# The depthwise convolutions of three token blocks on TensorE, beside the first gathers of layer 1

### Which function is being tuned?

```python
def conformer_conv(h, pw1_w, pw1_b, dw_w, dw_b, ln_g, ln_b, pw2_w, pw2_b):
    a, g = jnp.split(h @ pw1_w + pw1_b, 2, axis=-1)
    z = a * jax.nn.sigmoid(g)
    pad = CONV_WIDTH // 2                      # CONV_WIDTH = 31
    z = lax.conv_general_dilated(z, dw_w[:, None, :], window_strides=(1,), padding=[(pad, pad)], ...,
                                 feature_group_count=D_MODEL) + dw_b
    z = jax.nn.silu(layer_norm(z, ln_g, ln_b))
    return z @ pw2_w + pw2_b
...
for l in range(DEPTH):
...
    x = x + g1 * y                             # y: attention (l = 0) or conformer_conv (l = 1)
    x = x + g2 * peer_ffn(modulate(x, sh2, sc2), peer_wq[l], peer_keys[l], peer_down[l], peer_up[l])
...
def peer_ffn(h, wq, keys, w_down, w_up):       # blocks of 128 tokens
...
        idx = ...                              # top 16 of 16 x 16 candidates for each of 8 heads
        act = jax.nn.gelu(jnp.einsum('nhkd,nd->nhk', w_down[idx], xb), approximate=False)
        return jnp.einsum('nhk,nhkd->nd', g * act, w_up[idx])
```

### What was edited?

Blocks 1, 2 and 3 no longer have the stage `conv`; block 0 keeps it, in layer 0's last gathers. One new stage `wide`, beside the gathers of block 0 of layer 1, does the taps of the three blocks: VectorE makes 31 diagonal matrices for each of eight channel tiles, up to four in one instruction, into a ring of six; TensorE multiplies each with 384 shifted tokens and adds in PSUM; ScalarE copies the eight sums out with the bias. Three stages `smooth` (transposes, layer norm, silu) and the three projections follow beside the same gathers, so that beside blocks 1 and 2 only the norm and selection of the next block are left.

```diff
+TAP_SETS = [(lo, min(lo + 4, TAPS)) for lo in range(0, TAPS, 4)]
+WIDE_GROUPS = KD * len(TAP_SETS)
+WIDE_LEAD = 4
+WIDE_RING = 6
...
+    def wide(self, first, last):
+
+        s = Stage("wide", first=first, last=last, cost=(1.8,) * (WIDE_GROUPS + WIDE_LEAD))
...
+    def smooth(self, wide, b):
+
+        s = Stage("smooth", b=b, cost=(2, 1.5, 2.5, 2.5))
...
-    def pointwise_and_odd(pair, b):
+    def pointwise_and_wide(pair):
         stages = pointwise(pair)
         row = p.gate_row(1, G2)
-        conv = p.conv(b)
-        both = written(stages | {"v": conv}, POINTWISE_WITH_CONV, SHARED)
-        return both + alone(row) + alone(conv, PAD) + alone(p.project(b, "odd")) + ffn_prep(1, b)
+        wide = p.wide(1, NB)
+        order = written(stages, POINTWISE, SHARED) + alone(row) + alone(wide)
+        for b in range(1, NB):
+            order += alone(p.smooth(wide, b)) + alone(p.project(b, "odd", wide=True))
+        return order + ffn_prep(1, 1)
...
-    p.beside(1, 0, [lambda: pointwise_and_odd(2, 1)])
-    p.beside(1, 1, [lambda: odd(2)])
-    p.beside(1, 2, [lambda: odd(3)])
+    p.beside(1, 0, [lambda: pointwise_and_wide(2)])
+    p.beside(1, 1, [lambda: ffn_prep(1, 2)])
+    p.beside(1, 2, [lambda: ffn_prep(1, 3)])
...
# VectorE
+            def wide(s):
+                for i in range(WIDE_GROUPS + WIDE_LEAD):
+                    if i < WIDE_GROUPS:
+                        k, (lo, hi) = i // len(TAP_SETS), TAP_SETS[i % len(TAP_SETS)]
+                        n = hi - lo
+                        if i >= WIDE_RING:
+
+                            dve.wait_ge(diags_used, i - WIDE_RING + 1)
+                        dve.tensor_tensor(wide_diag[:, i % WIDE_RING, 0:n, :], ident[:, None, :].to_broadcast([P, n, P]),
+                                          taps[:, k, lo:hi, None].to_broadcast([P, n, P]), ALU.mult).then_inc(diags_made, 1)
+                    yield
...
# TensorE
+            def wide(s):
+                pe.wait_ge(S["z_ready"], s.z)
+                for i in range(WIDE_GROUPS + WIDE_LEAD):
+                    if i >= WIDE_LEAD:
+                        k, q = divmod(i - WIDE_LEAD, len(TAP_SETS))
+                        t = s.out[k]
+                        pe.wait_ge(diags_made, i - WIDE_LEAD + 1)
+                        if q == 0:
+                            claim(t)
+                        lo, hi = TAP_SETS[q]
+                        for w in range(lo, hi):
+                            ins = pe.matmul(psum[:, t.bank, 0:(s.last - s.first) * P], wide_diag[:, (i - WIDE_LEAD) % WIDE_RING, w - lo, :],
+                                            z_t[:, k, w + s.first * P:w + s.last * P], start=w == 0, stop=w == TAPS - 1)
+                        ins.then_inc(diags_used, 1)
+                    yield
+
+            def smooth(s):
+                pe.wait_ge(S["acc_ready"], s.acc)
+                claim(s.there)
+                for k in range(KD):
+                    ins = pe.transpose(psum[:, s.there.bank, k * P:(k + 1) * P], wide_acc[:, k, s.at * P:(s.at + 1) * P], ident[:])
+                ins.then_inc(full[s.there.bank], 1)
+                yield
+                yield
+                yield
+                pe.wait_ge(S["cn_ready"], s.cn + 1)
+                turn(s.back, wide_cn, KD)
+                yield
```

More of the change, by code:

```diff
@@ L315, in attend, with project @@
         return s
-    def project(self, b, which):
-        s = Stage("project", b=b, which=which, cost=(1, 1.3, 1.3, 1.5, 1.3, 2.5) if which == "even" else (2.5, 1.3, 1.3, 2.5))
+    def project(self, b, which, wide=False):
+        s = Stage("project", b=b, which=which, name="wide" if wide else None, cost=(1, 1.3, 1.3, 1.5, 1.3, 2.5) if which == "even" else (2.5, 1.3, 1.3, 2.5))
         s.rows = self.so_far("row_ready")
@@ L351, in conv_in @@
         s.z = self.take("z_ready", 2)
+        return s
+    def wide(self, first, last):
+        s = Stage("wide", first=first, last=last, cost=(1.8,) * (WIDE_GROUPS + WIDE_LEAD))
+        s.z = self.so_far("z_ready")
+        s.out = [self.tile(0) for _ in range(KD)]
+        for k in range(KD):
+            s.claim(WIDE_LEAD + k * len(TAP_SETS), s.out[k])
+        s.acc = self.take("acc_ready", KD)
+        return s
+    def smooth(self, wide, b):
+        s = Stage("smooth", b=b, cost=(2, 1.5, 2.5, 2.5))
+        s.at, s.acc = b - wide.first, wide.acc + KD
+        s.there, s.back = self.tile(), self.tile()
+        s.claim(0, s.there)
+        s.claim(3, s.back)
+        s.var = self.take("var_ready")
+        s.std = self.take("std_ready")
+        s.cn = self.take("cn_ready")
+        s.left = self.take("left_ready")
         return s
@@ L485 @@
 """
-POINTWISE_WITH_CONV = """
-n0 v0 n1 v1 n2 v2 m0 v3 m1 v4 m2 v5 c0 v6 c1 c2 v7 c3 c4 v8 c5 c6 v9 c7 c8 v10 c9 c10 v11 c11 c12 v12 c13 c14 v13 c15 v14
-"""
+POINTWISE = "n0 n1 n2 m0 m1 m2 c0 c1 c2 c3 c4 c5 c6 c7 c8 c9 c10 c11 c12 c13 c14 c15"
 def written(stages, words, share=1.0):
@@ L714, in trunk_kernel @@
         cn_t = at(7168, 1024).rearrange("p (k n) -> p k n", k=KD)
+        wide_diag = at(1024, WIDE_RING * 4 * P).rearrange("p (r w n) -> p r w n", r=WIDE_RING, w=4)
+        wide_acc = at(4096, 3072).rearrange("p (k n) -> p k n", k=KD)
+        wide_cn = at(1024, 1024)
+        wide_cn_t = at(2048, 1024).rearrange("p (k n) -> p k n", k=KD)
         params = sem("params_landed")
@@ L729, in trunk_kernel @@
         S = {n: sem(n) for n in (
-            "raw_ready", "even_ready", "odd_ready", "half_ready", "mixed_ready",
+            "acc_ready", "raw_ready", "even_ready", "odd_ready", "half_ready", "mixed_ready",
             "std_ready", "h_ready", "ht_ready", "h2_ready", "row_ready", "mod_ready", "qk_copied", "qk_summed", "qk_rotated",
@@ L740, in trunk_kernel @@
         taps_done = sem("taps_done")
+        diags_made, diags_used = sem("diags_made"), sem("diags_used")
         stored = sem("stored")
@@ L1093, in conv, with silu @@
                 yield
+                silu(s, cn_t)
+                yield
+            def wide(s):
+                for i in range(WIDE_GROUPS + WIDE_LEAD):
+                    k, q = divmod(i - WIDE_LEAD, len(TAP_SETS))
+                    if i >= WIDE_LEAD and q == len(TAP_SETS) - 1:
+                        t = s.out[k]
+                        n = (s.last - s.first) * P
+                        act.wait_ge(diags_used, i - WIDE_LEAD + 1)
+                        step(act.activation(wide_acc[:, k, :], tile_ap(t, n), ACT.Identity, bias=conv_par[:, 0, k:k + 1]))
+                        act.sem_inc(free[t.bank], 1)
+                        act.sem_inc(S["acc_ready"], 1)
+                    yield
+            def smooth(s):
+                yield
+                act.wait_ge(S["var_ready"], s.var + 1)
+                signal("std_ready", act.activation(std_v[:], meanvar[:, 1:2], ACT.Sqrt, bias=eps[:]))
+                yield
+                yield
+                silu(s, wide_cn_t)
+                yield
+            def silu(s, dst):
                 t = s.back
@@ L1096, in conv @@
                 for k in range(KD):
-                    ins = act.activation(cn_t[:, k, :], tile_ap(t, 1024)[:, k * P:(k + 1) * P], ACT.Silu,
+                    ins = act.activation(dst[:, k, :], tile_ap(t, 1024)[:, k * P:(k + 1) * P], ACT.Silu,
                                          bias=conv_par[:, 2, k:k + 1], scale=conv_par[:, 1, k:k + 1])
@@ L1101, in conv @@
                 act.sem_inc(S["left_ready"], 1)
-                yield
             def select(s):
@@ L1132, in _ @@
             run_phases({"turned": turned, "front_norms": front_norms, "lam": lam, "norm": norm, "heads": heads, "values": values, "gate_row": gate_row, "gating": gating, "attend": attend,
-                        "project": project, "conv_in": conv_in, "conv": conv, "select": select, "gather": gather}, "others")
+                        "project": project, "conv_in": conv_in, "wide": wide, "smooth": smooth, "conv": conv, "select": select, "gather": gather}, "others")
         @block.vector
@@ L1397, in conv, with moments @@
                     yield
+                moments(s)
+                yield
+                yield
+                normal(s, cn_tile)
+                yield
+            def moments(s):
                 t = s.there
@@ L1402, in conv, with normal, smooth @@
                 signal("var_ready", dve.bn_aggr(meanvar[:], stats[:].rearrange("p a n -> p (a n)")))
+            def normal(s, dst):
+                t = s.there
+                dve.wait_ge(S["std_ready"], s.std + 1)
+                step(dve.reciprocal(rstd_v[:], std_v[:]))
+                step(dve.tensor_scalar(dst, tile_ap(t, 1024), meanvar[:, 0:1], rstd_v[:], ALU.subtract, ALU.mult))
+                dve.sem_inc(free[t.bank], 1)
+                dve.sem_inc(S["cn_ready"], 1)
+            def wide(s):
[7 more added lines that the diff above has]
+                                          taps[:, k, lo:hi, None].to_broadcast([P, n, P]), ALU.mult).then_inc(diags_made, 1)
```

(12 more changed lines are left out.)

### What did one profiled run look like?

How to read it: one execution, slowest core, us unless ns; L and a number is a source line. 1 busy time by engine, 2 the same in 40 slices (tenths; PEclk the granted TensorE clock), 3 DMA queues, 4 the chain that set the end, 5 groups by cost and what they waited for, 6 DMA issues and landing times.

```text
span 3226.1 us, 38561 instructions
## 1 busy us (share of the span) xinstructions
PE 2352.4 (73%) x13032; PEld 919.0 (28%) x13032; DVE 2215.5 (69%) x5652; ACT 1284.6 (40%) x3707; POOL 1194.8 (37%) x1076
## 2 busy tenths in 40 slices
PE   6997778576775878876685796956686667867776
PEld 2335225122341235431151251511143112511110
DVE  2325875866568655869849968599948996795444
ACT  3223463345434553533434534333343433443333
POOL 1102343433334342335433434335433453344332
PEclk9998789688887888887797796967688667966666
DMA  8778999999999999999999999999999999999998
GB/s 333 260 300 344 415 375 423 410 398 406 410 422 414 418 401 421 391 422 410 419 404 416 401 418 420 392 404 397 421 399 421 405 421 391 421 399 422 421 421 357
DMA packets 169766, 1286.05 MB, mean 399 GB/s; under 512 B 19552, under 2 KB 20448, under 8 KB 23392
## 3 DMA queue, kind: packets, MB, share of 16 engines
q0 software_dynamic: 154368, 1124.14, 85.4%
q1 hardware_dynamic: 15200, 159.45, 11.9%
HBM read 1281.42 MB, written 2.10 MB: 398 GB/s over the span
## 4 chain that ended last, share of the span: by engine, by line
DMA 33%; PE 31%; DVE 20%; ACT 8%; issue 7%; POOL 1%; DVEq 0%; SPq 0%; ACTq 0%; POOLq 0%
DMA ring<-in_experts,expert 32%; PE psum L1798 11%; DVE ring L1500 8%; PE psum L1564 7%; PE psum L1578 4%; PE psum L1744 4%; DVE arena L1391 2%; PE psum L1536 1%; PE psum L1595 1%; ACT shares_of L1128 1%; ACT diag L1129 1%; DVE arena L1419 1%; PE psum L1550 1%; ACT acts L1127 1%; ACT L1127 1%
## 5 line engine op out<-in xcount | busy, mean ns | idle before, releaser
L1798 PE MATMUL psum<-ring,diag 64*64 64x512 f32 x8192 | 1430.3, 805 | 746.7 <-ACT diag L1129 739.8
L852 POOL DMA_INDIRECT ring<-in_experts,expert x1024 | 1169.0, 1142 | 1807.0 <-PE psum L1798 1666.0
L1500 DVE CUSTOM_DVE_ANT_0 ring<-ring,h 128x1024 f32<-128x1024 f32 x1024 | 1230.9, 1223 | 530.3 <-DMA ring<-in_experts,expert 499.9
L1127 ACT ACTIVATE acts<-dots 128x1 f32<-128x1 f32 x1024 | 206.7, 202 | 1475.0 <-DVE dots L1500 1431.4
L1798 PEld LDWEIGHTS psum<-ring,diag 64*64 64x64 f32 x8192 | 286.4, 162 | 1719.5 <-ACT diag L1129 1519.6
L1129 ACT ACTIVATE diag<-ident_half,shares_of 128x64 f32<-128x64 f32 x1024 | 356.4, 348 | 33.3
L1128 ACT ACTIVATE shares_of<-acts,gate 128x1 f32<-128x1 f32 x1024 | 302.0, 295 | 33.3
L1391 DVE SCALAR_TENSOR_TENSOR arena<-kept,taps,arena 128x128 f32<-128x128 f32 x960 | 262.6, 345 | 0.1
L1578 PEld LDWEIGHTS psum<-arena,weights 128*128 128x128 f32 x2048 | 234.2, 192 | 48.9 <-issue 47.0
L1578 PE MATMUL psum<-arena,weights 128*128 128x128 f32 x2048 | 245.7, 278 | 0.1
L878 ACT ACTIVATE arena<-psum 128x512 f32<-128x512 f32 (+1 forms) x105 | 65.5, 624 | 206.0 <-PE psum L1578 119.6
(11 more groups left out here) (166 smaller groups left out, 1519.3 us busy)
## 6 DMA issues: line engine op xcount, KB each, us to landing
weights<-in_chunks SPq DMA_DIRECT2D x70, 2048.0 KB
ring<-in_chunks POOLq DMA_DIRECT2D x46, 1024.0 KB, 7.2
ring<-in_experts,expert POOLq DMA_INDIRECT x1024
arena<-in_chunks SPq DMA_DIRECT2D x10, 512.0 KB
x<-in_x SPq DMA_DIRECT2D x1, 2048.0 KB, 19.8
kept<-in_chunks POOLq DMA_DIRECT2D x2, 1024.0 KB, 19.9
out_x<-x SPq DMA_DIRECT2D x4, 512.0 KB
ring<-in_ctx SPq DMA_DIRECT2D x1, 1024.0 KB, 9.6
```

The costliest lines, as they stand in the source:

```text
L852: pool.indirect_dma_start(out=ring[:, k, :], out_offset=None, in_=table, in_offset=bass.IndirectOffsetOnAxis(ap=expert[:, s.b % 2, n:n + 1 ...
L1127: step(act.activation(acts[:, k:k + 1], dots[:, k:k + 1], ACT.Gelu))
L1500: dve.tensor_tensor_reduce(out=ring[:, k, 0:D], in0=ring[:, k, 0:D], in1=h2[:, s.b % 2, :], scale=1.0, scalar=0.0, op0=ALU.mult, op1=ALU.a ...
L1798: pe.matmul(ffn_out[rows_out, r * COLS:(r + 1) * COLS], diag[rows_in, k, :], ring[rows_in, k, D + n * COLS:D + (n + 1) * COLS], start=Fals ...
```

### How long did it take before?

| | |
|---|---|
| measured time | 3227.9 us (3221.97 to 3231.93) |
| profiled execution | span 3226.1 us |
| busy: TensorE, VectorE, ScalarE, GpSimd | 2352.4, 2215.5, 1284.6, 1194.8 us |
| transfers | 1286.05 MB, mean 399 GB/s |
| gather products, L1798 | 1430.3 us busy on TensorE, 8192 records |
| dot products, L1500 | 1230.9 us busy on VectorE, 1024 |
| taps of the convolution, L1391 | 262.6 us busy on VectorE, 960 of 345 ns |
| chain that ended last, by engine | DMA 33%, PE 31%, DVE 20%, ACT 8%, issue 7% |

### What did the forecast say?

TensorE was to bound block 0 of layer 1: 459 us of work plus about 60 us of waits, about 520 us, 135 more; less 25 in blocks 1 and 2, 110 slower. Forecast 3335 us, range 3285 to 3380.

### Did it help?

The edit cost 4.6% of the run time.

The changed kernel takes 3375.3 us (median, 3373.06 to 3386.39) against 3229.05 us for the kernel before on the same chip: ratio 1.0463, 95% interval 1.0444 to 1.0483. It is 146 us slower.

The account below looks back on a forecast made before the run.

Parts of the forecast that it names:

- The taps' price: Block 0 of layer 1, TensorE: 248 products of 384 columns at about 0.68 us each, all 169 us.
- The bound: Block 0 of layer 1: TensorE's whole list at full clock, 459 us against 385.5 us for the block, becomes the bound.
- the gather products: Block 0 of layer 1, TensorE at full clock: gathers 128 x 0.99 = 127 us.
- The other items: Block 0, TensorE: pointwise products 58 us, three projections 44, expert queries 30, transposes, bias rows and key scores about 31.
- The waits: Block 0: about 60 us on top, TensorE waiting for z, three normalisations, weight chunks and VectorE's selection in the last 28 slots.
- The gain from VectorE: About 197 of 262.6 us leave VectorE, buying little; with moved weight chunks and less waiting, blocks 1 and 2 gain 25 us together.
- The way to the other side: TensorE's work fits beside block 0's gathers, near 385 us; blocks 1 and 2 keep 25 us; 3203 us; chance of faster 0.05.

### Why was the prediction right, and where its terms were off?

**The main cause.** The change puts more work on TensorE beside one block of gathers than that block has room for. TensorE is busy for 489.4 us there, in a block that took 385.5 us before; each gather's buffer comes free only through TensorE, so the gathers wait: the transfers ran at 405 GB/s in this block before, and fall to 260 GB/s while the taps run. The taps are the largest item of TensorE's work there: their 248 products take 173.4 us, and of the stretch of 228.4 us in which they stand TensorE is busy for 227.84 us. With only a quarter of these products, and everything else kept, the stretch fell to 129.8 us, the transfers there rose from 260 to 420 GB/s, and the kernel took 3279.2 us, against 3375.3 us with the whole change and about 3228 us before. With the same taps on TensorE spread over three blocks, one block at a time, it took 3230.6 us, 0.12% more than before (0.02 to 0.22%), although TensorE then spent 204.6 us on them. So it is the crowding, not the operation. But it is not TensorE's time alone: with a quarter of the tap products TensorE was busy for 374.0 us of that block, less than the 385.5 us that it took before, and the block still took 469.5 us. The three quarters of the products account for 96 of its 180 us more. Of the other 84 us, about 20 are the transfer of weights that moved into the block, at 420 GB/s; the rest is put down here to the order of the work that is left there, and only the part of two normalisations and projections in it was tested.

**Where the 150 us lie.** The crowded block has four stretches: the pointwise products (88.7 us), the taps (228.4), three normalisations with projections (114.9) and the expert selection (133.5). The transfers ran at 286, 260, 292 and 341 GB/s in them. Against the 420 GB/s that the stretch with a quarter of the taps reached, each lost its length x (1 - rate / 420): 28, 87, 35 and 25 us, 175 together. The block before, 385.5 us at 405 GB/s, lost 14 by the same count. The 161 us between them and the four 2 MB chunks moved in (8.4 MB at 420 GB/s, 20 us) make 181, and 179.9 us were measured. This is bookkeeping: it says where the transfers fell behind, not why. In the first two stretches TensorE is busy for 82.8 of 88.7 and 227.8 of 228.4 us, with too few gather products among its other work. In the third, work is handed between TensorE, ScalarE and VectorE. In the last, VectorE is busy for 109.8 of 133.5 us and the chain that ended last runs mostly through it, so there TensorE is not the bound. Blocks 1 and 2 gave back 30.4 us.

**The taps' price: right.** It was taken from products of 256 and 512 columns as 0.68 us each, 169 us in all; 173.4 us were measured, 0.699 us each. In the Trainium skill, FP8 and Floating Point Precision, section TensorE Precision Notes, true FP32 takes four passes through the array. An estimate from that page and the full clock of 2.4 GHz, if a pass takes one column a cycle, is 384 x 4 / 2.4 = 640 ns; the trace agrees within a tenth, with 699 ns.

**The bound: right for the taps and the pointwise products, not for the whole block.** The prediction summed TensorE's list for the crowded block to 459 us at full clock and said that this becomes the block's bound. TensorE was busy for 489.4 us. The term that was too small is the gather products: 127 us assumed at full clock, 157.5 us measured. The other items lie within some 6 us of their terms. In the last stretch, the selection, the granted clock was 0.73 and TensorE busy for only 89.3 of 133.5 us; there the gather products of some 34 slots took 52.0 us, 1.5 us each instead of 1.0. The price had been read in a stretch at clock 1.00 and did not hold in this one; the table of the kernel before has 1430.3 us for 1024 slots, 1.4 us each. In this stretch the chain runs mostly through VectorE, so it isn't shown that the dearer gather products made the block longer.

**The waits: too small.** 60 us were allowed on top for TensorE's waiting for z (the input of the taps), for the three normalisations, for weights and for VectorE's selection. It was idle for 76 us (565.5 less 489.4), 44 us of it in the selection and 25 us in the three normalisations; for z and for weights it had no idle time. These two terms together put the block at 565 instead of 520 us, which, less the 5 us by which the other blocks gave back more, is about the distance from the 3335 us predicted (its terms add up to 3338) to the 3375.3 us measured. As busy and idle time always add up to the block's length, this places the error and doesn't explain it. Both terms erred to the same side, and the time came out 5 us inside the upper end of the range of 3285 to 3380 us: the direction and its main cause were foreseen, the size only just.

**The gain from VectorE: right to call it little.** Three quarters of the convolution's 262.6 us left VectorE, and blocks 1 and 2 gained 30.4 us together against 25 predicted; about 20 us of that is the 8.4 MB of weights that left them. VectorE had room for its taps there: it was busy for 289 of 356 us in block 1 before. The exchange is also no bargain in engine time: a tap of one channel tile for three blocks cost VectorE 3 x 0.274 = 0.82 us (262.6 / 960 each), and now costs TensorE 0.70 us and VectorE 0.17 us (43.1 us of diagonals / 248).

**The projections: a smaller part.** Moving two of the three normalisations and projections back to their blocks took the kernel from 3375.3 to 3340.6 us. In the crowded block each of them is a chain over three engines in which few gathers pass, 24 in the stretch of three: it took 114.9 us, that of one 38.0 us. The gains of leaving out three quarters of the tap products, 96 us, and of moving the projections, 35 us, were not measured together; if they added up, some 15 us of the 146 would be left for the rest, the pointwise products without the convolution's phases between them above all, where the first 16 slots took 88.7 us. That part is argued from the stretches only. Nor was it tried to lay the slots more evenly over the crowded block, the rival that stays open. An estimate of its worth: with no idle time and the gather products at the 1.02 us that each slot took at full clock, TensorE's work would be about 462 us, so some 100 of the 565 us could be won at most, and the block would still be longer than 385.5 us.

**The way to the other side.** The prediction's rival was that TensorE's work fits beside the gathers, with the block near 385 us and the kernel at 3203 us. It fails on the amount, 489.4 us of TensorE's work against 385.5 us, and it shows in the stretch of the taps: one set of four taps and one slot's gather products take 2.78 + 1.02 = 3.8 us, while a slot at the pace of the transfers takes about 2.5 us (319.6 us for the 128 slots of the last block).

### What carries over to other kernels?

When work moves to another engine, sum that engine's list for each stretch between two fixed points, not for the whole kernel: TensorE was busy 73% of the span before and 74% after, and still became the bound of the taps' stretch. The Trainium skill, Perfetto Trace Analysis, section Optimization Strategy, says that a kernel whose most-contended engine changes over time may gain by interleaving those regimes; the runs here agree from the other side, since gathering the taps, with their normalisations and projections, into one block cost 146 us and spreading them over three cost 4. If an engine also frees the buffers of a transfer, count how many releases its list holds in each stretch. Here, during the pointwise products, TensorE was busy throughout one stretch of 80 us before the change and nearly so after it; with the products of 26 slots in it the transfers ran at 416 GB/s, with those of 17 at 288.

### What was not expected of the hardware?

With the taps spread over three blocks, each of the blocks had about 68 us more products on TensorE (204.6 / 3) and no taps on VectorE, and the time stayed as it was. TensorE's granted clock was 0.89 in each of the three, against 0.80, 0.77 and 0.76 in the same blocks before, where TensorE was busy for 296 of 385.5, 243 of 356 and 248 of 351.6 us instead of 338 of 397.3, 283 of 354.6 and 283 of 348.2 us. A mean between a half and one is a stretch with both levels in it, 1.2 and 2.4 GHz. So TensorE's busy time grew by 42, 40 and 35 us only, less than the 68 us put on it: the rest of its work went by at a higher clock. The gather products alone, 1024 records in each block, fell from 172.4, 181.9 and 186.0 us to 155.8, 157.6 and 159.7. The second and third of those blocks in the kernel before (stretch, length, busy time and instructions of TensorE, its weight loads, VectorE, ScalarE and GpSimd, granted clock, share of the DMA engines, GB/s):

```profile
2196.00:2552.00 356.00, 242.71 (x1397) 85.45 (x1396) 289.37 (x787) 137.67 (x427) 149.61 (x128) 0.77 1.00 412
2552.00:2903.60 351.60, 247.52 (x1397) 86.63 (x1397) 289.09 (x788) 137.72 (x427) 154.30 (x128) 0.76 1.00 409
```
